# Down weights of the two plain pairs of the first feed-forward laid out by output tile, in a hybrid attention block on eight cores

## What was changed

Pieces d0 to d3 hold the same numbers in another order. Piece d{k} now has the 128 x 128 blocks of all four hidden blocks for output tiles 2k and 2k + 1. So d1.0 and d1.1 read only d0, d1.2 and d1.3 only d1, d1.4 and d1.5 only d2, d1.6 and d1.7 only d3, and each piece's slot is given back when the second of its two tiles is done. PE waits for the split of piece d{m // 2} ahead of tile m in place of waiting for d1 and for d3 once. The sums are over the same blocks in the same order.

```diff
@@ -132,7 +132,8 @@
     pieces = []
     for n in FIRST_SPLITS:
-        pieces += [(n, PIECE, f"d{PLAIN - 1}.7" if n[0] == "d" else n)]
+
+        pieces += [(n, PIECE, f"d{PLAIN - 1}.{2 * int(n[1:]) + 1}" if n[0] == "d" else n)]
@@ -792,7 +793,7 @@
                 for i in range(2 * pairs[0], 2 * pairs[-1] + 2):
                     for n, (hi, right) in enumerate(((True, 0), (True, 1), (False, 0))):
-                        w = weight(f"d{i}", m)[0 if hi else 1]
+                        w = weight(f"d{m // 2}", 2 * PLAIN * (m % 2) + i)[0 if hi else 1]
@@ -801,8 +802,8 @@
             def plain_downs_ahead():
                 pe.wait_ge(hid_split, 2)
-                split_done(pe, "d1")
                 for m in range(AHEAD):
+                    split_done(pe, f"d{m // 2}")
@@ -815,7 +816,7 @@
                     if m == 0:
                         pe.wait_ge(hid_split, 2 * PLAIN)
-                        split_done(pe, "d3")
+                    split_done(pe, f"d{m // 2}")
@@ -2288,6 +2289,9 @@
         piece[f"d{i}"] = rows(down, i)
+    for k in range(2 * PLAIN):
+        piece[f"d{k}"] = np.concatenate([rows(down, i)[:, P * m:P * m + P] for m in (2 * k, 2 * k + 1)
+                                         for i in range(2 * PLAIN)], 1)
```

## The program it belongs to

```python
def swiglu(x, w_gate, w_up, w_down):
    return (jax.nn.silu(x @ w_gate) * (x @ w_up)) @ w_down

h = jnp.concatenate([meta, x], axis=1)                  # 528 tokens, 1024 wide
h = h + 0.5 * swiglu(rmsnorm(h, ffn1_norm[l]), ffn1_w_gate[l], ffn1_w_up[l], ffn1_w_down[l])   # hidden 2816
...
h = h + merged @ w_out[l]
h = h + 0.5 * swiglu(rmsnorm(h, ffn2_norm[l]), ffn2_w_gate[l], ffn2_w_up[l], ffn2_w_down[l])
```

## Baseline

| | |
|---|---|
| three runs, median (range) | 573.36 us (572.95 to 574.03) |
| the profiled execution, its own time | 570.84 us |
| its span, slowest core (core 3), and all cores | 569.0 us (565.3 to 569.0) |
| PE, matmuls busy | 549.7 us, 97% of the span |
| PE, weight loads busy | 469.9 us, 83% |
| DVE, ACT, POOL busy | 380.4, 212.4, 45.3 us |
| DMA | 101.99 MB, mean 179 GB/s |

### One profiled run, no edit

How to read it: one execution, slowest core, us unless ns; L and a number is a source line. 1 busy time by engine, 2 the same in 40 slices (tenths; PEclk the granted TensorE clock), 3 DMA queues, 4 the chain that set the end, 5 groups by cost and what they waited for, 6 DMA issues and landing times. The chain is left out here.

```text
span 569.0 us, 9745 instructions; the slowest of 8 cores (565.3 to 569.0 us)
## 1 busy us (share of the span) xinstructions
PE 549.7 (97%) x4099; PEld 469.9 (83%) x4099; DVE 380.4 (67%) x488; ACT 212.4 (37%) x302; POOL 45.3 (8%) x25
## 2 busy tenths in 40 slices
PE   8999999799999999999999999999999999999976
PEld 7999999799999999999999999985987746533321
DVE  4899987797988889797988986572866473200000
ACT  5836523333424434133424432053723657030000
POOL 0024000000000000000000100050183200000000
PEclk8999999799999999999999999999999999999999
DMA  7953114622324241421324231499995879999996
GB/s 213 317 185 102 38 38 134 199 75 60 133 69 149 75 149 42 145 75 55 139 68 149 75 130 36 130 311 322 318 330 191 264 243 330 341 338 313 333 326 229
DMA packets 31211, 101.99 MB, mean 179 GB/s; under 512 B 3648, under 2 KB 5184, under 8 KB 31168
## 3 DMA queue, kind: packets, MB, share of 16 engines
q1 hardware_dynamic: 30480, 100.82, 54.6%
q10 hardware_dynamic: 688, 0.56, 0.3%
HBM read 100.56 MB, written 0.26 MB: 177 GB/s over the span
## 5 line engine op out<-in xcount | busy, mean ns | idle before, releaser
L646 PE MATMUL ps<-xo_hi,slot_lo 128*128 128x264 f32 x288 | 82.1, 285 | 0.0
L646 PE MATMUL ps<-xo_hi,w_op_b 128*128 128x264 f32 x252 | 72.8, 289 | 2.9 <-DVE hid L1764 2.9
L646 PE MATMUL ps<-xo_lo,w_op_b 128*128 128x264 f32 x252 | 73.0, 290 | 0.0
L1731 DVE SCALAR_TENSOR_TENSOR h<-ps,h 128x528 f32<-128x528 f32 x80 | 56.0, 701 | 23.7 <-PE ps L835 17.4
L646 PE MATMUL ps<-xo_lo,w_op_a 128*128 128x264 f32 x252 | 71.6, 284 | 0.0
L646 PE MATMUL ps<-xo_hi,w_op_a 128*128 128x264 f32 x252 | 71.3, 283 | 0.0
L646 PEld LDWEIGHTS ps<-xo_hi,slot_lo 128*128 128x128 f32 x288 | 54.8, 190 | 0.0
L835 PE MATMUL ps<-hid_lo,down_hi 128*128 128x264 f32 x256 | 51.9, 284 | 0.0
L835 PE MATMUL ps<-hid_hi,slot_lo 128*128 128x264 f32 x256 | 51.9, 284 | 0.0
L835 PE MATMUL ps<-hid_hi,down_hi 128*128 128x264 f32 x256 | 51.6, 283 | 0.0
L1338 ACT ACTIVATE hid_hi<-hid 128x528 fp32r<-128x528 f32 x20 | 12.9, 646 | 103.2 <-PE ps L835 75.3
(11 more groups left out here) (336 smaller groups left out, 1191.0 us busy)
## 6 DMA issues: line engine op xcount, KB each, us to landing
slot<-weights SPq DMA_DIRECT2D x162, 512.0 KB, 10.0
slot<-weights SPq DMA_DIRECT2D x19, 384.0 KB, 17.5
slot<-weights SPq DMA_DIRECT2D x8, 448.0 KB, 4.5
h<-xT SPq DMA_DIRECT2D x8, 264.0 KB, 8.0
slot<-weights SPq DMA_DIRECT2D x5, 256.0 KB, 8.2
m_k<-rot ACTq DMA_DIRECT2D x2, 264.0 KB, 11.1
na_bias<-bias SPq DMA_DIRECT2D x1, 416.0 KB, 9.4
out<-merged SPq DMA_DIRECT2D x1, 256.0 KB, 2.0
```

The lines of the kernel that those rows point to most:

```text
L646: mm = nc.tensor.matmul(dst, x, y, start=first and n == 0, stop=last and n == 2)
L1731: stt(two(h[:, m, :]), banks(b), 0.5, two(h[:, m, :]), mul, add).then_inc(h_added, 1)
```

## A guess before measuring

It took slow cores to be bound by late g7, which stalls PE and lowers its clock. Core 6's 569.0 us would become 567.2, 1.8 less; scaled to 2.7 off the 573.36 us median, that gave 570.7 us, range 568.6 to 572.8.

## Timing with the edit

Run time stayed within half a per cent, down by 0.31%.

| | before | with the change |
|---|---|---|
| median (range) of 7 runs | 572.95 us (572.80 to 574.03) | 571.75 us (570.79 to 572.53) |
| ratio, 95% interval | | 0.9969 (0.9958 to 0.9981) |
| profiled execution, its own time | 570.84 us | 572.01 us |
| span, slowest core (all) | 569.0 us (565.3 to 569.0) | 570.2 us (565.0 to 570.2) |

The change makes the kernel 0.3% faster: 1.8 us by the ratio, 1.2 us between these medians. The two profiled executions stand the other way round, since the one of before was the fastest that any run of it gave.

What follows compares the result with a forecast made beforehand.

Steps and rivals of the forecast that it cites:

- The stall: Ahead of b2.5, PE waits for DVE's take_first because g7 lands late: 2.92 us on core 3, 0.48 on core 0.
- Every sign named: g6 issued near 71 us, g7 near 74, no DVE idle before L1741, clock 1.00, L1874 to pair 4 near 79.8 us.
- The second price, the clock: After core 3's PE wait the granted clock is 0.50 from 102.70 to 108.75 us, costing at most 3.0 us.
- stretch to pair 4: L1874 to take_first of pair 4's gate: each core should take core 0's 79.8 us, 4.3 less on core 3.
- Layout and PE's waits at 0: Same bytes in another order and nine more PE waits, already met: taken as 0, at the other end 1.2 us.
- Rival B: Cores fall into step and late weight streams get slower, pair 4 to end over 425.2 us: about 575 us, chance 0.04.
- late stretch: From take_first of pair 4 to the end: charged at core 0's 422.3 us on every core; above 423 means wrong.
- The scale to the median: A typical run's slowest core carries more stall than the profiled one, so 1.8 us becomes 2.7 off the 573.36 us median.
- rival A: Slowest core usually only starts late, without the stall, so the gain is 0 to 1.1 us: about 572.8 us, chance 0.11.
- the sum for the execution: Core 6 becomes slowest at 65.16 + 79.77 + 422.3 = 567.2 us against 569.0: 1.8 us less, 3.2 at best.

Runs made afterwards that it cites:

- layout only: New piece layout and PE's new waits, but d0 to d3 all released with d1.7 as in the kernel before: 0.9998 of the kernel before.
- second light before: Kernel before with half the bytes of every weight piece from gb on, run again on another chip: 0.9847 of the kernel before.
- light kernels: Kernel before and changed kernel, both with half the bytes of every weight piece from gb on: 0.9847 and 0.9764 of the kernel before.

## Review

### Why the prediction was right, and where it was off

**The stall, its cause and its removal: right.** Every sign named came true: g6 issued near 71 (72.8 on core 1, which starts 1.7 us later) and g7 near 74 (75.7), no idle time ahead of L1742, clock 1.00, 79.8 us on every core (79.6 to 79.7). The wait of PE for `take_first` is 0.24 us and not 0.5, as DVE arrives 0.1 us earlier and PE 0.1 later in the stretch than core 0 before.

**The second price, the clock: right in kind, of the right size on core 3 alone.** Some cores had the stall and kept the clock, and they give the price. In the second trace of the kernel before, core 4's PE waits 2.8 us and its clock is 1.000 over the whole span; core 3's waits 2.7 and its clock falls (the last line is core 4's):

```profile
core 3: 571.5 us, clock 0.993
core 4: 570.2 us, clock 1.000
...
PE ps L646 <- DVE hid L1764: 2.8, 1, 2.8
```

Core 4's stretch to pair 4 is 146.63 - 64.44 = 82.19 us, 2.5 above the changed kernel's 79.66, which is its wait less the 0.24 us that stay. Core 3 of layout only waited 3.27 us at full clock and lost 3.0. Where the clock fell, the stretch grew by more than the wait: by 0.5 to 0.7 us on cores 1, 5 and 6 of the first trace, by 1.7 on core 3, where it stayed at 0.50 for 6 us. So the clock's part is 0 to 1.7 us by core and mostly near 0.6, well under the 3.0 that the prediction gave as its most. The Trainium skill's rule ("TensorE: Matmul & The Clock Gate", section "Why this matters for your kernels"), that idle gaps between bursts of matmuls can bring the clock down, agrees in kind: it fell after gaps of 2.68 and 2.92 us and stayed up after 0.24 and 0.58. It also stayed up after 1.64, 2.81, 3.08 (core 7 of the second light before) and 3.27, so here the length of the gap alone does not decide.

**Layout and PE's waits at 0: right** within 0.2%, 0.9998 for layout only.

**Rival B came in part.** The term that was mis-sized is the late stretch. The prediction charged 422.3 us, the worst of the one trace, and named over 423 us as a sign of being wrong; it is 424.2 us on the mean core, and 425.5 on core 1 (570.2 - 144.71), whose 570.2 us is the very span that B had worked out. The kernel still became faster, since typical runs of the kernel before are longer than the one profiled: its own late stretch is 423.3 us in the second trace, so that sign was set too low for either kernel. B had a chance of 0.04 because core 0's DMA engines were full at 333 GB/s, share 1.01, so that a neighbour could take nothing. That does not hold as an argument: at shares of 0.99 to 1.03 the cores' rates from 520 to 540 us are 331 to 340 GB/s in the first trace of before, 321 to 328 in the second and 316 to 332 in the first with the change. A full share does not fix the rate; but as the kernel before varies by as much, these rates do not show a neighbour's hand either. The Trainium skill says that the two cores of a domain share its bandwidth ("HBM Reference", section "Specifications (TRN2)"), and also that a core alone gets well above its half, so my step from a rate near 358 GB/s to "little for a core alone to gain" did not follow from it. No run here let a core stream alone.

**The scale to the median: off.** The prediction took the median run to carry more stall than the profiled one and raised 1.8 to 2.7 us. Measured are 1.8 by the ratio and 1.2 by the medians. The profiled execution had the usual stall (81.8 us to pair 4 on the mean core, 81.6 in the second trace) and the shortest late stretch of all traces with full loads (421.6 against 423.3 us in the second), which can be 1.7 of the 2.5 us by which it lay under the median. So the forecast of 570.7 was 1.0 us too low, the range of 568.6 to 572.8 held the 571.75, and the direction was right; 571.75 lies as near to rival A's 572.8. That the sum for the execution, 1.8 us, met the ratio is luck, by two errors against each other: it had 3.1 us of stall less 1.4 given back on core 6, where the later core's stall is worth 4.0 us, as the light kernels show, and 2.2 of it come back late.

### What to carry to other kernels

A load that waits for a slot is late because of the last reader of the piece that holds it; cutting the pieces across the readers, so that each is finished early, moves loads into idle DMA time, here at no cost that could be measured, and one slot freed early does most of it. Before counting such a gain at the end, look for a later stage where the DMA engines are full on all cores: halving the bytes there, in both kernels, shows how much of the gain that stage takes back. One trace is one draw where cores compete: take late stretches from several executions, compare the two cores of each pair, and compare no two single cores of different executions.

### What the runs showed of the hardware that was not expected

- Of the two cores of a pair, one gets its burst late. In ten of twelve pairs (two traces of before, layout only) DVE then waits 2.3 to 3.5 us for g7 on one core and 0 to 0.4 on the other; in the other two pairs it waits 2.6 and 1.3, 2.5 and 1.2. Which core it is changes from run to run, with which of the two is later in its own time.
- DMA engines with a busy share of 0.99 to 1.03 moved 316 to 340 GB/s over the same 20 us of the kernel.
- The clock fell after PE's gaps of 2.68 and 2.92 us on some cores and stayed at 1.00 after 2.81, 3.08 and 3.27 us on others. Its fall cost 0.5 to 1.7 us.
- A single 512 KB piece landed in 3.1 to 4.6 us; the second of six issued together in 4.2 to 7.6.
